# A group's steps of an eight-core decoder layer in another order: carries in front of the next first join, inverse turned behind the second join, solve in front of the turned directions

## The chip, the cores and the metric

One Trainium2 chip, all eight cores of it. Every core computes 128 of the 1024 tokens of one decoder layer and runs the same program on its own data; no core talks to another. The metric is the device time of the slowest core in microseconds (us), as the median over several executions. The engines are TensorE (PE, with its weight loads PEld), VectorE (DVE), ScalarE (ACT), GpSimd (POOL) and the DMA queues issued by SyncE (SP) and ScalarE.

## What is computed

A hybrid decoder layer in float32: differential attention and an RWKV-7 recurrence side by side, gates, an output projection, cross-attention and a SwiGLU network, each with a LayerNorm behind it. The part that matters here is the recurrence of 16 heads of 64 over 1024 tokens:

```python
def step(state, inp):
    r_t, w_t, k_t, v_t, a_t, b_t = inp
    sa = jnp.einsum('bhvk,bhk->bhv', state, a_t)
    state = (state * w_t[:, :, None, :] + sa[..., None] * b_t[:, :, None, :]
             + v_t[..., None] * k_t[:, :, None, :])
    return state, jnp.einsum('bhvk,bhk->bhv', state, r_t)
```

Keys `k`, values `v` and receptance `r` are projections of the tokens (`x @ w_in`) mixed with the token before; `a` is the negative normalised key, `b` that key times a learned rate, `w` the decay.

## The kernel before

A core handles a window that ends with its own 128 tokens. The program runs in three stages: attention, recurrence, and the core's own rows (mixer output, cross-attention, feed-forward). The change lies in the recurrence alone, in `recurrence_stage` (L748).

**How the recurrence is tiled.** Two heads make a pair, eight pairs (`PAIRS`). The window has 16 chunks of 64 tokens; four chunks, two tiles of 128 tokens, make a *group*, so a pair has `G` = 4 groups and the stage has `GROUPS` = 32. Within a chunk the recurrence becomes a triangular system. GpSimd inverts its 16x16 diagonal blocks (they travel through DRAM, `update_maps` stored by ScalarE, gathered and scattered by SP), and TensorE joins blocks to 32 and to 64. Nearly all of these steps are 16 matmuls of 64x64 tiles:

- `join16` (L1275) and `grow16` (L1285): first join, masked by VectorE between them (`joined`, L1990); the sum goes into the inverse on VectorE (L2015).
- `join32` (L1293) and `grow32` (L1316): the same for the second level (L1990, L2032). `grow32` needs the inverse turned by `turn_32` (L1305) and copied by ScalarE (L1704).
- `turn_front` (L1214): six 128x128 transposes of the *next* group's B, K and V, copied to `tokens` by ScalarE (L1699). `key_map` (L1229), masked on VectorE (L1995); `turn_a` (L1241), the turned directions, copied by ScalarE (L1709); `key_values` (L1263), copied by ScalarE (L1722): all for the next group.
- `update_maps` (L1253, 32 matmuls) in every second group, copied (L1668) and stored with two DMAs issued by ScalarE (L1678).
- `solve` (L1325), copied by ScalarE to `from_state_and_values` (QW, L1719); `news_of_values` (L1337), `carries` (L1348), evicted by VectorE (`carry`, L2040), and `news_of_updates` (L1355).
- four `state_step`s (L1413) for the group before, each followed by VectorE's new state (L1985).
- `beside_chain`: the lora products (L1025) or the norms of the next pair's keys (L1051), which write the same PSUM banks as solve.

The front steps write PSUM banks 2 and 3 (`FRONT`), the joins, grow steps, solve and `beside_chain` banks 4 and 5 (`CHAIN`), so each waits until what was there has been read. Every engine has its own instruction stream, written out by hand in a function `group(n)`; semaphores tie them together. TensorE works for group n (back) and for group n + 1 (front) in one `group(n)`.

**Slots.** Between the steps `group(n)` calls `fill_slot(0)` to `fill_slot(8)`. In regular groups (n up to 26) a slot holds one *unit* of the next pair's key or value projection: three 128x128x512 products (L259, L260, L261: high by high, low by high, high by low part). Eight of the nine slots hold one, by `UNIT_SLOTS`. ScalarE and VectorE have `features_in(slot)` with the pair's element-wise work: for example slot 22 (in groups n % 4 == 1) is the square of the keys (L1544), on which the second norm half waits. In the late groups (n from 27) the slots hold products with late weights: each weight tile is loaded by SP, its high part is made by ScalarE (L240) and its low part by VectorE (L246), both for the product two places ahead, and two units are multiplied per slot. Other late slots hold turns and scaling of the memory tokens (L1109, L1611).

**Own groups.** In groups n % 4 == 2 the maps of the core's own tokens (`own_maps_of`, L1368) use the front's banks ahead of `turn_front`, so that the order there is another one.

Of the kernel before, what the change touches and what calls it, by code (L numbers as in the profile page):

```python
# [747 lines left out]
def recurrence_stage(nc, m, d, lora, weights):  # L748
# [16 lines left out]
    with ExitStack() as ctx:  # L765
# [246 lines left out]
        def _(pe):  # L1012
# [153 lines left out]
            UNIT_SLOTS = (1, 2, 3, 4, 5, 6, 7, 8)  # L1166
# [58 lines left out]
            def key_map(n):  # L1225

                pe.wait_ge(tok_out, 2 * n + 2)
                for l, cc, h, tk in tiles_of(n):
                    last = mm(PS[half_of(cc), FRONT + h, l * CHUNK:(l + 1) * CHUNK], K[half_of(h), tk], A[half_of(h), tk],  # L1229
                              start=True, stop=True)  # L1230
                last.then_inc(km_mm, 1)

            def turn_a(n):

                if n:
                    pe.wait_ge(turn32_out, n)
                else:
                    pe.wait_ge(km_out, 1)
# [59 lines left out]
            def turn_32(n):  # L1298

                if n + 1 < GROUPS:  # L1300
                    pe.wait_ge(km_out, n + 2)
# [116 lines left out]
            def group(n):  # L1418
# [11 lines left out]
                if own:  # L1430
                    own_maps_of(n // G)
                    fill_slot(1)
                elif front:
                    turn_front(ahead)
                if back:
                    grow16(n)
                if own:
                    pe.wait_ge(own_out, n // G + 1)
                    turn_front(ahead)
                state_step(n - 1, 0)  # L1440
                if not own:
                    fill_slot(1)
                if back:
                    join32(n)
                if front:
                    key_map(ahead)
                state_step(n - 1, 1)
                fill_slot(2)
                if back:
                    turn_32(n)  # L1450
                state_step(n - 1, 2)
                fill_slot(3)
                if back:
                    grow32(n)
# [4 lines left out]
                state_step(n - 1, 3)  # L1459
                fill_slot(4)  # L1460
                if back:
                    solve(n)
# [4 lines left out]
                fill_slot(5)  # L1467
                fill_slot(6)
                if front:
                    beside_chain(n)  # L1470
                if back:
# [4 lines left out]
                fill_slot(7)  # L1476
                fill_slot(8)
# [28 lines left out]
        def _(act):  # L1506
# [179 lines left out]
            def group(n):  # L1686
# [14 lines left out]
                features_in(1, 2)  # L1701
# [4 lines left out]
                features_in(3)  # L1706
# [10 lines left out]
                if back:  # L1717
                    act.wait_ge(qw_mm, n + 1)
                    a.copy(QW[:, :, :, :].rearrange("p h l n -> p h (l n)"), both(CHAIN, 0, 2 * P)).then_inc(qw_out, 1)  # L1719
# [53 lines left out]
        def _(dve):  # L1773
# [224 lines left out]
            def group(n):  # L1998

                back, front, ahead = n >= 0, n + 1 < GROUPS, n + 1  # L2000

# [20 lines left out]
                if front:  # L2022
                    dve.wait_ge(km_mm, ahead + 1)
                    masked(kmap[:, :, :, :], FRONT, H_STRICT).then_inc(km_out, 1)
                new_state(n - 1, 1)
                features_in(2)
                new_state(n - 1, 2)
# [715 lines left out]
```

## Time and profile before

| | |
|---|---|
| median of 3 executions | 1090.07 us (1087.93 to 1101.75) |
| profiled execution, slowest core | 1081.88 us |
| its span, first to last instruction | 1080.3 us (eight cores: 1072.9 to 1080.3) |
| PE busy in the span | 999.3 us, 92% |
| DVE / ACT / POOL busy | 594.8 / 499.1 / 272.9 us |
| granted clock, mean over the span | 0.981 on this core |

The profile is one execution; all times in it count from the first instruction. The recurrence's groups run from about 346 to 851 us. The length of a matmul is modelled, and neighbours overlap in the record, so the starts are the surer numbers.

### The profile page before, as it was taken

The numbers are of one execution on the slowest core, as the hardware profiler recorded it, in microseconds if no ns is written. First come the engines' busy times: TensorE is split into PE (matmuls) and PEld (weight loads), VectorE is DVE, ScalarE is ACT, GpSimd is POOL, SyncE is SP. The second block draws the span as 40 slices with busy tenths as digits, with TensorE's granted clock in tenths as the row PEclk, the third lists the DMA queues.
The fourth block names the chain that finished last, engine by engine and source line by source line (L and its number), as shares of the span: only waits on it lengthen the run. The fifth ranks groups of instructions, "written<-read, shape, count | busy, mean of one in ns | idle before, by whom it ended". The sixth has DMA issues, their size and how long they took to land. (4 is left out here: it accounts for less than half of the span.)

```text
span 1080.3 us, 29924 instructions; the slowest of 8 cores (1072.9 to 1080.3 us)
## 1 busy us (share of the span) xinstructions
PE 999.3 (92%) x11184; PEld 759.8 (70%) x11184; DVE 594.8 (55%) x980; ACT 499.1 (46%) x793; POOL 272.9 (25%) x687
## 2 busy tenths in 40 slices
PE   7999899999798999999999999999989898879995
PEld 6777667878586777677676767776667776657773
DVE  4121455555363545554554645556775377578886
ACT  4111333443644544353544444444565355457773
POOL 0200100000025555545555445545820000000000
PEclk9999899999899999999999999999999999989998
DMA  8911711101143222122222222224976299669990
GB/s 214 182 40 40 181 39 39 25 17 40 51 119 82 46 41 39 35 36 44 40 42 46 45 44 46 45 44 119 302 190 211 80 306 312 219 213 305 300 330 20
DMA packets 142252, 123.37 MB, mean 114 GB/s; under 512 B 71536, under 2 KB 112256, under 8 KB 142112
## 3 DMA queue, kind: packets, MB, share of 16 engines
q1 hardware_dynamic: 122864, 109.60, 36.9%
q0 software_dynamic: 1920, 6.09, 2.8%
q10 hardware_dynamic: 17328, 5.77, 2.5%
q8 instruction: 93, 1.52, 0.6%
q14 instruction: 47, 0.39, 0.1%
HBM read 114.61 MB, written 6.83 MB: 112 GB/s over the span
## 5 line engine op out<-in xcount | busy, mean ns | idle before, releaser
L259 PE MATMUL PS<-x_high,high 128*128 128x512 f32 (+1 forms) x480 | 201.0, 419 | 3.1 <-DVE low L246 1.6
L261 PE MATMUL PS<-x_high,low 128*128 128x512 f32 (+1 forms) x480 | 180.1, 375 | 0.0
L260 PE MATMUL PS<-x_low,high 128*128 128x512 f32 (+1 forms) x480 | 179.7, 374 | 0.0
L246 DVE TENSOR_TENSOR low<-late_raw,high 128x1024 fp32r<-128x1024 f32 (+1 forms) x105 | 125.4, 1204 | 46.7 <-ACT high L240 45.0
L240 ACT CAST high<-late_raw 128x1024 fp32r<-128x1024 f32 (+1 forms) x105 | 107.2, 1033 | 42.1 <-PE PS L261 39.0
L2119 POOL TENSOR_TENSOR substitution_term<-blocks_inverted,blocks 64x15 f32<-64x15 f32 (+7 forms) x240 | 91.9, 383 | 113.7 <-DMA blocks<-maps_out 81.4
L259 PEld LDWEIGHTS PS<-x_high,high 128*128 128x128 f32 x480 | 90.4, 188 | 30.2 <-issue 10.2
L261 PEld LDWEIGHTS PS<-x_high,low 128*128 128x128 f32 x480 | 90.5, 189 | 17.2
L260 PEld LDWEIGHTS PS<-x_low,high 128*128 128x128 f32 x480 | 90.9, 189 | 8.4
L2121 POOL TENSOR_TENSOR blocks_inverted<-blocks_inverted,substitution_term 64x15 f32<-64x15 f32 (+7 forms) x240 | 86.1, 359 | 34.4 <-POOL substitution_term L2119 0.2
L246 DVE TENSOR_TENSOR low<-raw,high 128x1024 fp32r<-128x1024 f32 (+1 forms) x41 | 49.4, 1207 | 53.2 <-ACT high L240 53.2
L259 PE MATMUL PS<-high,turned_high 128*128 128x512 f32 (+1 forms) x160 | 64.6, 404 | 10.3 <-DVE low L246 5.7
L259 PE MATMUL PS<-high,x_high 128*128 128x512 f32 x144 | 59.1, 410 | 14.0 <-DVE low L246 11.6
L260 PE MATMUL PS<-low,turned_high 128*128 128x512 f32 (+1 forms) x160 | 61.6, 385 | 0.0
L261 PE MATMUL PS<-high,turned_low 128*128 128x512 f32 (+1 forms) x160 | 61.5, 385 | 0.0
L240 ACT CAST high<-raw 128x1024 fp32r<-128x1024 f32 (+1 forms) x41 | 42.0, 1027 | 38.3 <-PE PS L261 25.3
L1985 DVE TENSOR_SCALAR state<-PS,chunk_end_decay 128x64 f32<-128x64 f32 x120 | 33.7, 280 | 47.3 <-PE PS L1413 46.8
L260 PE MATMUL PS<-low,x_high 128*128 128x512 f32 x144 | 58.4, 406 | 0.0
L261 PE MATMUL PS<-high,x_low 128*128 128x512 f32 x144 | 58.0, 403 | 0.0
L2138 POOL TENSOR_TENSOR turned_inverse<-inverse_blocks_by_head,const_sb 128x128 f32<-128x128 f32 x64 | 32.1, 521 | 83.1 <-DMA inverse_blocks_by_head<-blocks_back 70.6
L259 PEld LDWEIGHTS PS<-high,turned_high 128*128 128x128 f32 x160 | 30.4, 190 | 25.3 <-issue 19.4
L1990 DVE TENSOR_TENSOR joined<-PS,const_sb 128x128 f32<-128x128 f32 x64 | 18.5, 289 | 52.1 <-PE PS L1275 40.6
(331 smaller groups left out, 2031.0 us busy)
## 6 DMA issues: line engine op xcount, KB each, us to landing
raw<-in_w_in SPq DMA_DIRECT2D x37, 512.0 KB, 5.4
late_raw<-in_w_ffn_in SPq DMA_DIRECT2D x25, 512.0 KB, 8.0
late_raw<-in_w_in SPq DMA_DIRECT2D x16, 512.0 KB, 12.0
late_raw<-in_w_ckv SPq DMA_DIRECT2D x15, 512.0 KB, 9.0
more_raw<-in_w_ffn_in SPq DMA_DIRECT2D x15, 512.0 KB, 9.1
late_raw<-in_w_ffn_out SPq DMA_DIRECT2D x15, 512.0 KB, 8.0
extra_raw<-in_w_in SPq DMA_DIRECT2D x13, 512.0 KB, 5.6
maps_out<-update_maps ACTq DMA_DIRECT2D x32, 128.0 KB, 2.6
```

Of the source, the lines that this page charges most:

```text
L240: self.nc.scalar.copy(self.parts(n)[0], self.view(self.raw, self.raw_of[n], shape)).then_inc(self.hi_out, 1)
L246: self.nc.vector.tensor_tensor(low, self.view(self.raw, self.raw_of[n], shape), high, ALU.subtract).then_inc(self.lo_out, 1)
L259: mm(out, left[0], right[0], start=start, stop=False, skip_group_check=shared)
L260: mm(out, left[0], right[1], start=False, stop=False, skip_group_check=shared)
L261: return mm(out, left[1], right[0], start=False, stop=stop, skip_group_check=shared)
L1985: v.tensor_scalar(H[:, (c + 1) % 4, :], PS[:, STATE + cc, l * CHUNK:(l + 1) * CHUNK], chunk_end[:, i % 2, c:c + 1], None, ALU.mult).then_i ...
L1990: return v.tensor_tensor(joined[:, :, :, :].rearrange("p h l n -> p h (l n)"), both(CHAIN, 0, 2 * ODD), m.half(H_LEVEL + level).unsqueeze( ...
L2119: chain.link(nc.gpsimd.tensor_tensor(part, inv[:, 0:c, j:j + 1].to_broadcast([CHUNK, c, n]), lt[:, j:j + 1, c:BLOCK].to_broadcast([CHUNK, ...
L2121: ins = nc.gpsimd.tensor_tensor(inv[:, 0:c, c:BLOCK], inv[:, 0:c, c:BLOCK], part, ALU.add)
L2138: ins = nc.gpsimd.tensor_tensor(TH[:, n % 2, cc, :, :].rearrange("p l (b i) -> p l b i", i=BLOCK), src.unsqueeze(2).to_broadcast([P, 2, NB ...
```

## The change

The order of the steps in TensorE's `group(n)` is another one, and ScalarE's and VectorE's orders follow. The carries and updates of group n come at its end, behind slots 7 and 8, directly ahead of the first join of group n + 1. The projection units lie in slots 0 to 7 and not in 1 to 8, so there is one between the first join and `turn_front`. `turn_32` follows `join32`; `key_map` follows `grow32`; `solve` comes ahead of `turn_a` and `update_maps`; slot 5 comes ahead of `key_values`; `beside_chain` ahead of slot 6. Own groups have an order of their own. The waits on the front's banks follow: `turn_32` waits for the tokens, `key_map` for the turned inverse's copy, `turn_a` for the masked key maps. On ScalarE the copy of QW moves ahead of the copy of the turned directions; on VectorE the mask of the key maps moves behind the second addition.

```diff
--- before.py
+++ after.py
@@ -1163,7 +1163,7 @@
                                    (wh[:, 0, halves(half)], wl[:, 0, halves(half)]), k == 0, False)
                 last.then_inc(split.used, 1)
 
-            UNIT_SLOTS = (1, 2, 3, 4, 5, 6, 7, 8)
+            UNIT_SLOTS = (0, 1, 2, 3, 4, 5, 6, 7)
 
             def fill(i, slot):
 
@@ -1225,6 +1225,8 @@
             def key_map(n):
 
                 pe.wait_ge(tok_out, 2 * n + 2)
+                if n:
+                    pe.wait_ge(turn32_out, n)
                 for l, cc, h, tk in tiles_of(n):
                     last = mm(PS[half_of(cc), FRONT + h, l * CHUNK:(l + 1) * CHUNK], K[half_of(h), tk], A[half_of(h), tk],
                               start=True, stop=True)
@@ -1232,10 +1234,7 @@
 
             def turn_a(n):
 
-                if n:
-                    pe.wait_ge(turn32_out, n)
-                else:
-                    pe.wait_ge(km_out, 1)
+                pe.wait_ge(km_out, n + 1)
                 for l, cc, h, tk in tiles_of(n):
                     at_slot = (2 * cc + l) * CHUNK
                     last = mm(PS[half_of(h), FRONT, at_slot:at_slot + CHUNK], A[half_of(h), tk],
@@ -1298,7 +1297,7 @@
             def turn_32(n):
 
                 if n + 1 < GROUPS:
-                    pe.wait_ge(km_out, n + 2)
+                    pe.wait_ge(tok_out, 2 * n + 4)
                 else:
                     pe.wait_ge(carry_out, n)
                 for l, cc, h, tk in tiles_of(n):
@@ -1429,52 +1428,59 @@
                 fill_slot(0)
                 if own:
                     own_maps_of(n // G)
-                    fill_slot(1)
                 elif front:
                     turn_front(ahead)
                 if back:
                     grow16(n)
+                state_step(n - 1, 0)
+                fill_slot(1)
                 if own:
                     pe.wait_ge(own_out, n // G + 1)
                     turn_front(ahead)
-                state_step(n - 1, 0)
-                if not own:
-                    fill_slot(1)
                 if back:
                     join32(n)
+                    if not own:
+                        turn_32(n)
+                state_step(n - 1, 1)
+                fill_slot(2)
+                if own:
+                    turn_32(n)
+                    state_step(n - 1, 2)
+                    fill_slot(3)
+                if back:
+                    grow32(n)
                 if front:
                     key_map(ahead)
-                state_step(n - 1, 1)
-                fill_slot(2)
+                if own:
+                    state_step(n - 1, 3)
+                    fill_slot(4)
+                else:
+                    state_step(n - 1, 2)
+                    fill_slot(3)
                 if back:
-                    turn_32(n)
-                state_step(n - 1, 2)
-                fill_slot(3)
-                if back:
-                    grow32(n)
+                    solve(n)
                 if front:
                     turn_a(ahead)
                 if maps is not None:
                     update_maps(maps, FRONT + 1)
-                state_step(n - 1, 3)
-                fill_slot(4)
-                if back:
-                    solve(n)
+                if not own:
+                    state_step(n - 1, 3)
+                    fill_slot(4)
+                fill_slot(5)
                 if front:
                     key_values(ahead, maps)
                 if back:
                     news_of_values(n)
-                fill_slot(5)
-                fill_slot(6)
                 if front:
                     beside_chain(n)
+                fill_slot(6)
+                fill_slot(7)
+                fill_slot(8)
                 if back:
                     carries(n)
                     news_of_updates(n)
                     if n % G == G - 1:
                         own_reads(n // G)
-                fill_slot(7)
-                fill_slot(8)
 
 
             for u in range(2 * KT):
@@ -1698,12 +1704,15 @@
                         act.wait_ge(tok_turned, 2 * ahead + l + 1)
                         a.copy(tok[:, ahead % 2, l, :, :].rearrange("p a n -> p (a n)"),
                                PS[:, FRONT + l, 0:3 * P]).then_inc(tok_out, 1)
-                features_in(1, 2)
+                features_in(1)
                 if back:
                     act.wait_ge(turn32_mm, n + 1)
                     a.copy(TC32[:, :, :, 0:ODD], both(FRONT, 0, 2 * ODD).rearrange("p h (l n) -> p h l n", n=ODD)
                            ).then_inc(turn32_out, 1)
-                features_in(3)
+                features_in(2, 3)
+                if back:
+                    act.wait_ge(qw_mm, n + 1)
+                    a.copy(QW[:, :, :, :].rearrange("p h l n -> p h (l n)"), both(CHAIN, 0, 2 * P)).then_inc(qw_out, 1)
                 if front:
                     act.wait_ge(at_mm, ahead + 1)
                     a.copy(rhs[:, ahead % 2, :, :, 0:CHUNK],
@@ -1714,9 +1723,6 @@
                 if n > 0 and n % G == 0:
                     copy_y(n // G - 1)
                 features_in(4)
-                if back:
-                    act.wait_ge(qw_mm, n + 1)
-                    a.copy(QW[:, :, :, :].rearrange("p h l n -> p h (l n)"), both(CHAIN, 0, 2 * P)).then_inc(qw_out, 1)
                 if front:
                     act.wait_ge(kv_mm, ahead + 1)
                     a.copy(rhs[:, ahead % 2, :, :, CHUNK:2 * CHUNK], quads(both(FRONT, 0, P))).then_inc(kv_out, 1)
@@ -1998,6 +2004,7 @@
             def group(n):
 
                 back, front, ahead = n >= 0, n + 1 < GROUPS, n + 1
+                own = back and n % G == G - 2
 
                 def features_in(slot):
                     feature_step(*place(ahead, slot))
@@ -2019,19 +2026,22 @@
                 if back:
                     dve.wait_ge(x_mm, 2 * n + 2)
                     join(1).then_inc(x_out, 1)
-                if front:
-                    dve.wait_ge(km_mm, ahead + 1)
-                    masked(kmap[:, :, :, :], FRONT, H_STRICT).then_inc(km_out, 1)
                 new_state(n - 1, 1)
                 features_in(2)
-                new_state(n - 1, 2)
-                features_in(3)
+                if own:
+                    new_state(n - 1, 2)
                 if back:
                     dve.wait_ge(t_mm, 2 * n + 2)
                     at_level = TH[:, n % 2, :, :, ODD:CHUNK]
                     v.tensor_tensor(at_level, both(CHAIN, 0, 2 * ODD).rearrange("p c (l i) -> p c l i", i=ODD), at_level,
                                     ALU.add).then_inc(t_out, 1)
-                new_state(n - 1, 3)
+                if front:
+                    dve.wait_ge(km_mm, ahead + 1)
+                    masked(kmap[:, :, :, :], FRONT, H_STRICT).then_inc(km_out, 1)
+                new_state(n - 1, 3 if own else 2)
+                features_in(3)
+                if not own:
+                    new_state(n - 1, 3)
                 features_in(4)
                 features_in(5)
                 features_in(6)
```

## Rows read from the trace of the kernel before

**Rows 1.** Busy time by stretch (columns: engine busy, clock, DMA share, GB/s)

```profile
360.00:740.00 380.00, 372.72 (x6950) 267.35 (x6946) 205.31 (x479) 169.06 (x316) 197.93 (x530) 1.00 0.24 43
740.00:860.00 120.00, 107.16 (x1513) 86.07 (x1506) 69.10 (x111) 62.89 (x93) 33.71 (x59) 0.97 0.67 195
```

**Rows 2.** Waits of TensorE (in total, times, longest), 360 to 740 us, then 740 to 860 us

```profile
PE PS L1229 <- ACT tokens L1699: 2.1, 7, 0.3
PE PS L1263 <- issue: 1.6, 2, 0.8
PE PS L1337 <- issue: 1.5, 2, 0.8
...
PE PS L1285 <- DVE joined L1990: 2.6, 2, 2.0
PE PS L1316 <- ACT inverse L1704: 1.1, 2, 0.8
PE PS L259 <- ACT in_context_rate L1611: 1.1, 1, 1.1
```

**Rows 3.** Timeline (start, us), TensorE in group 9: maps, unit, solve, values, news, units, norm

```profile
482.58 1.11 PE L1253 MATMUL PS<-B,A 64*64 64x64 f32 x32
...
483.74 0.50 PE L259 MATMUL PS<-x_high,high 128*128 128x512 f32 x1
...
484.63 0.67 PE L1325 MATMUL PS<-a_and_values,turned_inverse 64*64 64x128 f32 x16
...
485.12 0.41 PE L1263 MATMUL PS<-tokens,key_maps 64*64 64x64 f32 x16
...
485.35 0.41 PE L1337 MATMUL PS<-tokens 64*64 64x64 f32 x16
...
485.69 0.50 PE L259 MATMUL PS<-x_high,high 128*128 128x512 f32 x1
...
487.48 0.65 PE L1051 MATMUL PS<-key_direction,const_sb 64*64 64x512 f32 x2
```

**Rows 4.** Timeline, TensorE from group 8 to group 9: last product, join, transposes, grow

```profile
475.85 0.40 PE L261 MATMUL PS<-x_high,low 128*128 128x512 f32 x1
...
476.17 0.43 PE L1275 MATMUL PS<-turned_inverse,update_maps 64*64 64x32 f32 x16
...
476.54 0.33 PE L1214 MATMUL PS<-const_sb,B 128*128 128x128 f32 x1
...
477.35 0.43 PE L1285 MATMUL PS<-joined,inverse 64*64 64x32 f32 x16
```

**Rows 5.** Timeline, TensorE in group 29: last product of a unit, first transpose

```profile
785.88 0.39 PE L261 MATMUL PS<-high,own_x_low 128*128 128x512 f32 x1
...
786.11 0.27 PE L1214 MATMUL PS<-const_sb,B 128*128 128x128 f32 x1
```

**Rows 6.** Timeline, ScalarE in group 9: maps copied, stored, keys squared, QW copied

```profile
483.84 0.59 ACT L1668 COPY update_maps<-PS 128x512 f32<-128x512 f32 x1 [0.61 <-PE PS L1253]
...
484.56 1.26 ACTq L1678 DMA_DIRECT2D maps_out<-update_maps  x2
...
485.92 0.73 ACT L1544 ACTIVATE key_direction<-key,cols_sb 128x512 f32<-128x512 f32 x1 [1.50 <-issue]
...
486.55 0.57 ACT L1719 COPY from_state_and_values<-PS 128x512 f32<-128x512 f32 x1
```

**Rows 7.** Timeline, group 28: key values on TensorE, next high part on ScalarE

```profile
776.83 0.41 PE L1263 MATMUL PS<-tokens,key_maps 64*64 64x64 f32 x16
...
777.88 1.06 ACT L240 CAST high<-late_raw 128x1024 fp32r<-128x1024 f32 x1
```

**Rows 8.** Timeline, group 28 to 29: carry, low part, and the grow step waiting for the mask

```profile
782.96 0.40 DVE L2040 TENSOR_TENSOR carry<-PS,const_sb 128x256 f32<-128x256 f32 x1
...
783.27 1.22 DVE L246 TENSOR_TENSOR low<-late_raw,high 128x1024 fp32r<-128x1024 f32 x1
...
788.90 0.43 PE L1285 MATMUL PS<-joined,inverse 64*64 64x32 f32 x16 [1.98 <-DVE joined L1990]
```

## Prediction

> **What bounds the kernel now.** I read the page first: TensorE is the engine that is busy nearly all the time. The windows then show where there is room. Between 360 and 740 us, where the recurrence's regular groups 1 to 26 lie back to back, TensorE is busy for 372.7 of 380 us; from 740 to 860 us, where the late groups 27 to 31 lie, for 107.2 of 120 us, VectorE for 69.1 and ScalarE for 62.9 [rows 1]. TensorE's own work and its few waits set the end, the granted clock is 1.00 in the first stretch, and nothing in the change removes a matmul. So a reordering can win only waits and switches and lose only new ones. The list of waits names them. In the regular stretch key maps wait 2.1 us in seven own groups for the tokens' copies on ScalarE, and 3.1 us in four groups end with "issue", without a releaser; of the 7.3 us idle that leaves 2.1. In the late stretch 2.6 us go to the first join's mask and 1.1 to the memory's scaling [rows 2]. Busy time is modelled, so I priced steps by starts: from the first matmul of a step to the first of the next.
>
> **The price list.** In group 9: update maps and a state step 1.16, one unit of three projection products 0.89, solve 0.49, key values 0.23 in front of another small step, 0.34 for the same 16 matmuls in front of a unit [rows 3]. Inside a run a product takes 0.23 (785.88 to 786.11) [rows 5], so the second unit of a pair adds 0.69: a pair takes 1.58, and splitting one costs 2 x 0.89 - 1.58 = 0.2 us. The first join takes 0.37, the six transposes of the turned front 0.81 up to the grow step [rows 4].
>
> **Part 1, the slots.** The projection units move from slots 1 to 8 to slots 0 to 7: eight as before. Four stand alone (0 to 3) and two pairs follow (4, 5 and 6, 7), as before with 1 to 4, 5, 6 and 7, 8: no difference. The own groups get slots 0 to 5 alone and one pair: 0.2 us more, seven times, and a switch of the front's transposes less (0.1): 0.1 x 7 = 0.7 us.
>
> **Part 2, a unit behind the first join, carries in front of it.** Small 64x64 steps and 128x128 ones alternate. The front's transposes (B, K, V) are 128x128, and stood between two small steps; now a unit stands ahead of them. A unit followed by them takes 0.23 for its last product [rows 5], against 0.32 in front of a small step (475.85 to 476.17) [rows 4]: 0.09 saved. The updates are now followed by the first join and not by a unit: 0.34 - 0.23 = 0.11 saved [rows 3]. Over 20 groups that aren't own, 0.2 x 20 = 4.0 us. Against it: the norm products of 14 groups stood directly ahead of the carries, and their 64x64 tiles could overlap; now two units stand between them, and nothing bounds that loss but the saving itself. I take 2.0 us saved; the bounds are 0 and 4.0. The Trainium skill ("TensorEngine Tiling (Array Packing)", Key Properties) says that a change of tiling mode drains TensorE; by that rule the number of changes is what counts. The trace agrees: 0.32 against 0.23 for the same product.
>
> The carries' eviction (VectorE, 0.40 us [rows 8]) was covered by two units and a join and is now covered by join and one unit, 1.2 us: enough in a regular group. In exchange the unit covers the first join's mask, so the short lags of grow and second join go: 1.0 us in all, a guess, half of the 2.1 us of idle that have no other name [rows 2].
>
> **Part 3, own groups.** Here the second join and key maps followed the turned directions directly, and key maps waited 0.3 us for the tokens [rows 2]. Now state step 1 and unit 2 stand between: 2.1 us won, against the 0.7 us of part 1. The new lone solve in front of slot 5 leaves the key values' cover at one unit, 0.89, against two copies on ScalarE, QW's (0.57 [rows 6]) and the turned directions', which is smaller: marginal, taken as zero.
>
> **Part 4, the chains inside a group.** The inverse is turned behind the second join and copied under unit 2; grow, key maps, unit 3, solve. The second addition has key maps, a state step and a unit (about 0.23 + 0.23 + 0.89 = 1.35 us) as cover; the masked key maps have step, unit and solve (1.6 us). VectorE's work in between is one operation each of the size of the carry's (0.40). The QW copy goes ahead on ScalarE and is ready some 4 us before the carries. No wait here, and none removed.
>
> **Part 5, the norm in groups n % 4 == 1 (seven of them).** This is the term against the change. ScalarE is one queue: copy the update maps (483.84), issue their two stores (484.56, 1.26 us), square the keys of slot 22 (485.92 to 486.65) [rows 6]. The squares end 4.07 us behind the first update-map matmul (482.58). The norm products need them. Before, they started 4.90 us behind it, held by the QW copy, which ended at 487.12 (two units in a row took 1.79, not 1.58: 0.2 us of wait) [rows 3, 6]. Now solve stands ahead of the maps and only one pair of units ahead of the norm: 1.16 + 1.58 + 0.23 + 0.34 = 3.31 us. The squares arrive 0.75 us later, plus about 0.2 us until a matmul starts (as from 487.12 on): a new wait of 0.95 us, less the 0.2 us that goes: 0.75, of which 0.1 is spare. 0.65 x 7 = 4.6 us lost. The Trainium skill ("PSUM — Partial Sum Buffer", Engine vs sequencer instructions) calls ScalarE's queue strictly first in, first out. By that rule the early QW copy can't help the squares, as they stay behind the stores; the rows show the same order.
>
> **Part 6, the late groups 27 to 31.** Their slots hold products of late weights, each needing a high part (ScalarE, 1.06) and a low part (VectorE, 1.22), two slots ahead [rows 7, 8]. Three things change. (a) ScalarE's high part of slot 5 stands behind the key-value copy, which now waits until unit 5 is done: the high part begins at kv + 1.05 (776.83 to 777.88) and ends at 2.1 [rows 7], the low part by 3.4, while slot 7 is reached at 0.57 + 1.58 = 2.2: up to 1.2 us in groups 27 to 29. (b) In groups 29 and 30 unit 5 waits for the memory's scaling in slot 4 (1.1 us and more [rows 2]); solve, key values and news filled that time and no longer do: about 1.0 us. (c) VectorE's low parts of slots 7 and 8 stand behind the carry, which now waits for products 7 and 8 of TensorE. From the end of the carries: eviction until 0.7, low part until 1.95, next slot 0 reached at 0.6 (updates and join): 1.3 us. But before, VectorE was late there too: carry evicted at 782.96, grow at 788.90 only, with 1.98 us of wait [rows 8]; only the excess counts. I take 1.0 for group 27, 2.0 for 28, 1.5 for 29, 1.0 for 30, and 0.5 for 31, whose carries now stand straight ahead of the last state steps: 6.0 us. Bounds: 0, where existing waits absorb all, and 12: 3 x 1.2 + 2 x 1.0 + 5 x 1.3, all of them at full price. The turned inverse's wait behind the gate's sigmoid (0.8 us, the inverse copy) goes [rows 2]: -0.8.
>
> **Sum.** +0.7 - 2.0 - 1.0 - 2.1 + 4.6 + 6.0 - 0.8 = +5.4, about +5. The profiled execution took 1081.9 us (span 1080.3), so 1087. The median shown is 1090.07, 8.2 above the profile; I add the difference to it: 1095 us.
>
> **Rivals.** *The forecast*, between +1 and +10 us (1091 to 1100): 0.50. *The covers pay* (the other side): the late groups' existing waits absorb part 6 and the norm's wait is met by time won ahead of it. For it: the 1.98 us and 2.6 us of wait that are there already [rows 2, 8]. Price: 0.7 - 4.0 - 1.0 - 2.1 - 0.8 = -7.2, and with half of part 5 -4.9: 1085; it decides once the late groups together lose under 0.6 us, where the sum is zero. 0.27. *Issue gaps move*: the 3.1 us without a releaser lie in the key values or news [rows 2]; another order could lose them or move them. 3 us less or more than the forecast, 1092 or 1098; it is inside the other cases. *Nothing measurable*: each wait moves as far as it was moved: 1090; 0.08. *The late stretch chains up*: (a) and (c) feed each other, as the carry holds low parts and these hold the products that the carries stand behind. 12 instead of 6: 1101, and 1105 if the DMA queue too, whose loads wait for parts used, falls behind by a few us. 0.15.
>
> **Range and chances.** The range takes the covers' case and most of the chain's: 1082 to 1105. About 2% (22 us) is what a measurement of this kernel can tell from no change. Winning 22 us would need more than all waits of both stretches (7.3 + 12.8 = 20.1 us of idle): 0.03 with the spread of the medians (1087.9 to 1101.8). Slower by 22 us needs the late stretch at twice its upper bound: 0.05. Within 2%: 0.92.
>
> **What would show it.** Part 2: from the last updates through the first join no unit, and a unit directly ahead of the front's transposes. Part 3: no wait of key maps on tokens. Part 5: in seven groups an idle of 0.7 to 1 us ahead of the norm, released by the ScalarE square. Part 6: 740 to 860 us longer by 5 to 7 us, with slot-0 and slot-7 products waiting for low parts. The stretch 360 to 740 should keep its length within 2 us. Wrong would be: a new wait per group in every group (carry or tokens), or an own stage that changes its length.

## The result, and the profile after

| | before | after |
|---|---|---|
| median in this comparison | 1095.91 us (1087.93 to 1134.94, 4 executions) | 1122.2 us (1117.05 to 1126.77, 4 executions) |
| ratio after to before | | 1.025, 95% interval 1.0168 to 1.0332 |
| the same kernel once more, below | 1083.37 us | 1102.85 us, ratio 1.0182, interval 1.0167 to 1.0197 |
| profiled execution, span | 1081.88, 1080.3 us | 1117.05, 1115.5 us |

The change makes the kernel slower, by about 1.8%: the interval of the second comparison excludes 1 and lies below 1.02. The forecast was 1095 us with a range to 1105: wrong. The page of the profile after, its first two parts; the clock's row is in tenths of full speed, for 40 slices:

```profile
span 1115.5 us, 29955 instructions; the slowest of 8 cores (1091.0 to 1115.5 us)
...
PE 1021.6 (92%) x11184; PEld 775.4 (70%) x11184; DVE 597.7 (54%) x980; ACT 499.7 (45%) x793; POOL 274.9 (25%) x687
...
PEclk9999899999888888999999999999899999989998
```

VectorE, ScalarE and GpSimd are busy as long as before. The page shows the slowest core, and that core isn't like the others. The list of cores of the same execution (span, mean granted clock), and below it windows of core 6 (PE busy, PEld, DVE, ACT, POOL, granted clock, DMA share, GB/s):

```profile
core 0: 1093.1 us, clock 0.981
...
core 6: 1115.5 us, clock 0.950
```

```profile
280.00:360.00 80.00, 78.31 (x576) 62.52 (x576) 35.53 (x59) 35.86 (x56) 20.40 (x54) 0.81 0.36 85
360.00:440.00 80.00, 79.38 (x1310) 57.09 (x1306) 38.81 (x89) 33.82 (x62) 39.05 (x103) 0.81 0.19 35
```

Core 6 works at a clock of 0.81 in a stretch that begins ahead of the recurrence's first group and that ends near 448 us; core 0 has 1.00 there. All four executions after the change in this comparison had cores at a mean clock of 0.93 to 0.96, in the repeat of the same kernel none had, and executions of the kernel before show such cores too (one of 1160 us, at 0.86), so the 1.0182 of the repeat is what I explain.

The windows that answer to [rows 1] have moved bounds, as the groups now end later (core 0):

```profile
340.00:740.00 400.00, 391.69 (x7230) 279.92 (x7230) 214.97 (x491) 182.19 (x336) 219.42 (x568) 1.00 0.23 43
740.00:860.00 120.00, 97.81 (x1360) 77.02 (x1361) 65.21 (x106) 58.66 (x88) 28.03 (x54) 0.94 0.61 191
```

In the late stretch TensorE is busy for 97.8 us of 120 where it was 107.2, and its clock is 0.94 where it was 0.97. The waits of TensorE on core 0 (in total, times, longest), which answer to [rows 2]; the first line is 357 to 739 us, where it is the only wait, the others are 735 to 865 us. The last line is from the kernel before (core 7, 740 to 860 us), and [rows 2] don't show it:

```profile
PE PS L1051 <- ACT key_direction L1550: 6.2, 7, 0.9
...
PE PS L259 <- DVE low L246: 7.8, 7, 1.6
PE PS L1284 <- DVE joined L1996: 3.5, 2, 1.9
PE PS L259 <- ACT decay_sum L1617: 2.5, 1, 2.5
PE PS L259 <- ACT in_context_rate L1617: 2.2, 1, 2.2
PE PS L259 <- ACT running_decay L1586: 1.5, 1, 1.5
...
PE PS L259 <- DVE low L246: 2.8, 3, 2.0
```

The token wait is gone, the norm's wait is there in seven groups, and in the late stretch projection products wait for low parts (`low`) seven times, 7.8 us, where three such waits of 2.8 us stood before. `decay_sum` and `in_context_rate` are names of a shared buffer that the memory's scaling writes (L1617, before L1611), in groups 29 and 30.

**Where the time lies.** I measured each group from its first join to the next on all eight cores. The table gives means over the cores, in us. "Clock" is the sum of (1 - granted clock) over slices of 1 us in groups 27 to 30: what TensorE loses in slow slices if it is busy in them, so a slight overstatement. "Rest" is the length less that; I call a difference in it waits, though it also holds steps that got longer. The two rows of the change are the same kernel, and so are the last two rows: they show how far two executions differ. The 397.1 of the first holds the slow stretch of two cores; the other six have 394.5.

| kernel | groups 0 to 26 | groups 27 to 30 | clock | rest | 27, 28, 29, 30 |
|---|---|---|---|---|---|
| before | 390.6 | 90.2 | 2.1 | 88.1 | 20.9 23.6 22.7 23.0 |
| the change (first) | 397.1 | 104.5 | 6.4 | 98.1 | 26.3 26.6 25.6 26.1 |
| the change (repeat) | 395.5 | 105.0 | 8.1 | 96.9 | 26.0 26.0 26.2 26.8 |
| `regular_new` | 395.3 | 91.8 | 3.0 | 88.8 | 24.1 23.9 20.9 23.0 |
| `late_new` | 390.2 | 100.4 | 3.6 | 96.8 | 23.2 24.6 26.1 26.5 |
| `late_slot5` | 395.8 | 95.4 | 3.8 | 91.6 | 24.2 23.4 22.9 24.9 |
| `late_carry` | 395.6 | 101.8 | 6.8 | 94.9 | 24.7 25.1 25.4 26.6 |
| `late_both` | 396.0 | 93.8 | 4.0 | 89.7 | 24.1 23.5 22.2 24.0 |
| `slot5_27_28` | 394.8 | 100.2 | 6.0 | 94.2 | 24.0 23.6 26.0 26.6 |
| `late_qw` | 396.0 | 101.2 | 4.9 | 96.3 | 26.0 25.5 25.9 23.8 |
| `store_behind` | 388.6 | 103.3 | 6.8 | 96.5 | 25.7 25.0 26.2 26.4 |
| `before_store` | 387.6 | 90.9 | 3.6 | 87.3 | 20.9 24.6 22.4 23.1 |
| `best` | 389.3 | 91.7 | 4.1 | 87.6 | 22.5 25.0 21.2 23.0 |
| `best_again` | 390.6 | 91.7 | 4.3 | 87.4 | 21.9 25.5 21.3 23.0 |

The change adds 4.9 us in groups 0 to 26 and 14.8 in groups 27 to 30, 19.7 together; the repeat measured 1102.85 - 1083.37 = 19.5. Of the 14.8, 8.8 are waits and 6.0 clock. The first execution of the same kernel has 10.1 and 4.3, so the sum is sure to about half a us and the split only to 1.5 or so. The clock follows the pauses: all 29 slow stretches that the eight cores of the repeat have in these groups begin in or close behind a wait of TensorE of about 1.5 us or more. But a pause isn't always followed by one, as is shown below.

### The profile page after: what moved, and what is told of

Its sections match the earlier page's. It is cut to its first block and busy times, and to the rows that moved or that the text cites. A ratio compares the mean times of both kernels' runs of the same rounds, so it can differ in the third digit from the quotient of the medians.

```text
span 1115.5 us, 29955 instructions; the slowest of 8 cores (1091.0 to 1115.5 us)
## 1 busy us (share of the span) xinstructions
PE 1021.6 (92%) x11184; PEld 775.4 (70%) x11184; DVE 597.7 (54%) x980; ACT 499.7 (45%) x793; POOL 274.9 (25%) x687
## 5 line engine op out<-in xcount | busy, mean ns | idle before, releaser
L259 PE MATMUL PS<-x_high,high 128*128 128x512 f32 (+1 forms) x480 | 206.9, 431 | 3.0 <-DVE low L246 2.1
L261 PE MATMUL PS<-x_high,low 128*128 128x512 f32 (+1 forms) x480 | 184.6, 385 | 0.0
L260 PE MATMUL PS<-x_low,high 128*128 128x512 f32 (+1 forms) x480 | 184.5, 384 | 0.0
L259 PEld LDWEIGHTS PS<-x_high,high 128*128 128x128 f32 x480 | 94.2, 196 | 51.1 <-issue 33.1
L2129 POOL TENSOR_TENSOR substitution_term<-blocks_inverted,blocks 64x15 f32<-64x15 f32 (+7 forms) x240 | 87.9, 366 | 143.8 <-DMA blocks<-maps_out 111.7
L261 PEld LDWEIGHTS PS<-x_high,low 128*128 128x128 f32 x480 | 94.8, 198 | 17.4
L260 PEld LDWEIGHTS PS<-x_low,high 128*128 128x128 f32 x480 | 95.3, 199 | 8.2
L259 PE MATMUL PS<-high,x_high 128*128 128x512 f32 x144 | 59.2, 411 | 14.8 <-DVE low L246 12.4
L2148 POOL TENSOR_TENSOR turned_inverse<-inverse_blocks_by_head,const_sb 128x128 f32<-128x128 f32 x64 | 36.0, 582 | 93.2 <-DMA inverse_blocks_by_head<-blocks_back 81.3
L1715 ACT COPY from_state_and_values<-PS 128x512 f32<-128x512 f32 x32 | 18.7, 585 | 75.8 <-PE PS L1324 75.8
L1705 ACT COPY tokens<-PS 128x384 f32<-128x384 f32 x64 | 27.7, 481 | 52.4 <-PE PS L1214 49.1
```

Of the source, the lines that this page charges most:

```text
L259: mm(out, left[0], right[0], start=start, stop=False, skip_group_check=shared)
L260: mm(out, left[0], right[1], start=False, stop=False, skip_group_check=shared)
L261: return mm(out, left[1], right[0], start=False, stop=stop, skip_group_check=shared)
L1705: a.copy(tok[:, ahead % 2, l, :, :].rearrange("p a n -> p (a n)"), PS[:, FRONT + l, 0:3 * P]).then_inc(tok_out, 1)
L2129: chain.link(nc.gpsimd.tensor_tensor(part, inv[:, 0:c, j:j + 1].to_broadcast([CHUNK, c, n]), lt[:, j:j + 1, c:BLOCK].to_broadcast([CHUNK, ...
L2148: ins = nc.gpsimd.tensor_tensor(TH[:, n % 2, cc, :, :].rearrange("p l (b i) -> p l b i", i=BLOCK), src.unsqueeze(2).to_broadcast([P, 2, NB ...
```

## The experiments

The diffs are against the kernel after, except where they name the one before.

**The change again, `whole`.** No edit.

> The whole change once more, beside the parts. Theory A (late chain): the late groups 27 to 31 lose some 15 us on a core at full clock and the regular ones 4; ratio 1.015 to 1.03. Theory B (rhythm and clock): the new rhythm lets the granted clock fall to about 0.8 on some cores for a long stretch of the regular groups, so that the slowest core loses 10 us more than the cores at full clock. Then every run with the regular order shows it and none without.

1102.85 us against 1083.37, ratio 1.0182 (1.0167 to 1.0197); clocks of 0.972 to 0.980 on all cores, spans 1092.8 to 1101.7. Theory B's stretch at 0.8 isn't there, so it isn't the new rhythm that brings it.

**Which half: `regular_new` and `late_new`.** One takes the new order in groups up to 26, the other from 27 on, with the waits that belong to each.

```diff
+        def new_order(n):
+            return n < 27          # late_new: n >= 27
...
-            UNIT_SLOTS = (0, 1, 2, 3, 4, 5, 6, 7)
+            UNIT_SLOTS = (1, 2, 3, 4, 5, 6, 7, 8)     # late_new alone
...
+                if new_order(n):
...
+                else:
...
```

> Only groups up to 26 in the new order, the late groups 27 to 31 in the old one. Theory A: +4 us (+0.4%), nearly all of it the norm's wait of 0.95 us in seven groups. Theory B: +10 us or more, with a core pair at about 0.8 of the clock between 280 and 450 us.

> Only the late groups 27 to 31 in the new order; regular groups with the old order and the units in slots 1 to 8. Theory A: +13 to +15 us (+1.3%), with TensorE waiting for low parts (L246) six or seven times. Theory B: under +8 us and no long stretch of lower clock.

`regular_new`: 1089.05 us, 1.0044 (1.0024 to 1.0064). `late_new`: 1093.24 us, 1.0093 (1.0074 to 1.0113). The late half is the larger, and the two add to 1.4%, not to 1.8%. The table tells what the rest is. Waits nearly add up: 0.7 and 8.7 us in groups 27 to 30, 8.8 with both. The clock doesn't: 0.9 and 1.5 us, but 6.0 with both (4.3 in the first execution). `regular_new` also lengthens group 27 by 3.2 us, though that group has the old order: what reaches it is the end of group 26. Of the 3.2 us, 0.8 are rest and 2.3 clock. The timeline of `whole` there (core 2; start, length, in brackets the idle time before and what ended it):

```profile
739.34 0.69 DVE L1829 TENSOR_TENSOR B<-in_context_rate,decay_sum 128x512 f32<-128x512 f32 x1 [1.27 <-PE PS L1240]
...
742.12 0.69 DVE L1847 SCALAR_TENSOR_TENSOR key<-in_context_rate,key 128x512 f32<-128x512 f32 x1
...
742.58 0.43 PE L1274 MATMUL PS<-turned_inverse,update_maps 64*64 64x32 f32 x16
742.99 0.42 DVE L2050 TENSOR_TENSOR carry<-PS,const_sb 128x256 f32<-128x256 f32 x1 [0.17 <-DVE key L1847]
743.33 0.68 DVE L1852 TENSOR_TENSOR K<-key,decay_sum 128x512 f32<-128x512 f32 x1
743.56 0.30 PE L1214 MATMUL PS<-const_sb,B 128*128 128x128 f32 x1 [0.55 <-DVE carry L2050]
...
743.93 0.78 DVE L1976 CAST own_x_low<-x_low 128x1024 fp32r<-128x1024 f32 x1
744.63 1.28 DVE L246 TENSOR_TENSOR low<-raw,high 128x1024 fp32r<-128x1024 f32 x1
...
745.83 0.28 DVE L1996 TENSOR_TENSOR joined<-PS,const_sb 128x128 f32<-128x128 f32 x1
...
746.36 0.43 PE L1284 MATMUL PS<-joined,inverse 64*64 64x32 f32 x16 [1.96 <-DVE joined L1996]
```

The first join is issued at 742.58, right behind the carries. VectorE still finishes the pair's features, then the carry, K, a cast and a low part, and reaches the mask only at 745.83. Group 27's slot 0 holds no product that would cover this, and grow waits 1.96 us. VectorE is late because of the first line: it writes the next B only when the turned directions (L1240) are done, and in the new order these stand behind solve. In the kernel before (core 2, first line) B starts without a wait, 5.26 us ahead of the first join at 735.67; in `whole` it starts 3.24 us ahead of it. About 0.7 us of that is the unit that has moved from slot 8 to slot 0: in `best`, where group 26 has the old order but these slots, B starts 4.57 us ahead (mean over the cores). The carry's new place is not the cause: in `late_both` below, which has group 26's carries where they were (core 2, the other two lines), B waits as long, and so does grow:

```profile
730.41 0.72 DVE L1823 TENSOR_TENSOR B<-in_context_rate,decay_sum 128x512 f32<-128x512 f32 x1
...
738.30 0.69 DVE L1836 TENSOR_TENSOR B<-in_context_rate,decay_sum 128x512 f32<-128x512 f32 x1 [1.35 <-PE PS L1240]
...
745.35 0.43 PE L1284 MATMUL PS<-joined,inverse 64*64 64x32 f32 x16 [1.98 <-DVE joined L2003]
```

Group 27 takes 24.1 us there, and 22.5 and 21.9 in `best` and `best_again`, whose group 26 has the old order (with the units in slots 0 to 7 and the stores moved).

**What in the late half: `late_slot5`, `late_carry`, `late_both`.** The first puts slot 5 behind the key values and the news again from group 27 on; the second puts the carries ahead of slots 7 and 8 again from 26 on; the third does both.

```diff
-                fill_slot(5)
+                if n < 27:
+                    fill_slot(5)
                 if front:
                     key_values(ahead, maps)
                 if back:
                     news_of_values(n)
+                if n >= 27:
+                    fill_slot(5)
```

```diff
                 fill_slot(6)
-                fill_slot(7)
-                fill_slot(8)
+                if n < 26:
+                    fill_slot(7)
+                    fill_slot(8)
                 if back:
                     carries(n)
...
+                if n >= 26:
+                    fill_slot(7)
+                    fill_slot(8)
```

> The whole change, but in the groups from 27 on slot 5 stands behind the key values and the news of values again, as before. The whole change cost 1.018 of the time before, some 15 us of it in the late groups. Theory A1 (ScalarE's high parts stand behind the key-value copy, and the waits of slot 5 are no longer filled): 3 x 1.2 + 2 x 1.0 = 5.6 us come back, ratio about 1.013. Rival A2 (the carries' place alone): nothing comes back.

> The whole change, but in the groups from 26 on the carries and updates stand ahead of slots 7 and 8 again, as before; slot 5 stays ahead of the key values. Theory A1: at most 2 us come back. Rival A2 (VectorE's low parts of slots 7 and 8 stand behind the carry, which waits for products 7 and 8): five or six boundaries at 1.3 us, 6 to 8 us come back, ratio about 1.011.

> Both moves back at once in the late groups, the rest as in the whole change. If the two causes add, 12 us come back, ratio 1.006 to 1.008, near the one of the regular groups alone (1.0044). If they are one chain, as the high part, the low part and the carry wait for one another, the gain is less than the sum of the two.

`late_slot5`: 1093.06 us, 1.0105 (1.0037 to 1.0172). `late_carry`: 1106.44 us, 1.0211 (1.0148 to 1.0275). `late_both`: 1092.57 us, 1.008 (1.0037 to 1.0123). Slot 5's place is the main cause: groups 27 to 30 go from 105.0 to 95.4 us, 5.4 us of it waits and 4.3 clock. The carries' place gives 2.0 and 1.3, hardly more than two executions of one kernel differ by, and the whole time can't tell it, as its interval contains 1.0182. It takes from the waits for low parts, 4.7 us instead of 7.6, and gives some of it back: the one at the start of group 28 grows from 1.6 to 2.5 us and the mask's of group 29 from 1.7 to 2.2 (means over the cores). Both together take 7.2 us of waits, about the sum of the two (7.4), and 4.1 of clock. How slot 5 does it, in group 28 of `whole` (core 2):

```profile
787.16 0.46 PE L1262 MATMUL PS<-tokens,key_maps 64*64 64x64 f32 x16
...
787.75 0.37 ACT L1728 COPY a_and_values<-PS 128x256 f32<-128x256 f32 x1 [1.79 <-PE PS L1262]
...
788.01 2.95 ACT L240 CAST high<-late_raw 128x1024 fp32r<-128x1024 f32 x3
...
789.17 2.36 DVE L246 TENSOR_TENSOR low<-late_raw,high 128x1024 fp32r<-128x1024 f32 x2 [1.88 <-ACT high L240]
790.54 0.47 PE L259 MATMUL PS<-high,own_x_high 128*128 128x512 f32 x1 [1.09 <-DVE low L246]
```

ScalarE's high part of a product two slots on stands in its queue behind the key-value copy, which now waits until slot 5 is done: idle 1.79 us, then the high part at 788.01, the low part behind it, and slot 7 at 790.54, where slot 6's second unit had begun at 788.60 and would have been done some 0.8 us later. In the waits of `late_slot5` (core 2, 735 to 865 us) the low parts are down to three, the mask is as it was, the scaling less:

```profile
PE PS L259 <- DVE low L246: 4.4, 3, 1.7
PE PS L1284 <- DVE joined L1999: 4.4, 3, 1.9
PE PS L259 <- ACT in_context_rate L1620: 1.5, 1, 1.5
PE PS L259 <- ACT decay_sum L1620: 1.4, 1, 1.4
```

**Slot 5 in two groups: `slot5_27_28`.** It was meant to part my (a), the high part, from (b), the unfilled wait of groups 29 and 30.

```diff
-                fill_slot(5)
+                if n not in (27, 28):
+                    fill_slot(5)
...
+                if n in (27, 28):
+                    fill_slot(5)
```

> The whole change, with slot 5 behind key values and news in groups 27 and 28 alone. It parts the 10 us that slot 5's place cost in all late groups. If high parts behind the key-value copy are the cause (a), groups 27 and 28 get 1.2 us shorter each, and 2 us more for the unfilled wait in 27: 4.4 us. If the unfilled waits of memory scaling in 29 and 30 are the cause (b), these two groups keep 25.4 and 27.8 us and the ratio stays above 1.013.

1101.95 us, 1.0138 (1.0077 to 1.0199); the interval contains 1.0182, so the groups have to tell. Groups 27 and 28 are 2.0 and 2.4 us shorter than with the change, 29 and 30 by 0.2 each: 4.8 of the 9.6 us of slot 5 in all. The groups don't part (a) from (b), though, as 27 and 29 have both. The waits do (means over the cores, `whole` against `late_slot5`): for (a) the three waits for low parts ahead of slot 7 in groups 27, 28 and 29, 1.1 us each, are gone, 3.3 in all. For (b) the waits of slot 5 fall from 1.4 to 0.8, 2.2 to 1.5 and 2.6 to 1.4 us in groups 27, 29 and 30, 2.5 in all, and key values wait 0.7 us more in group 30.

**The scaling behind two copies: `late_qw`.** In group 30 slot 5 of `whole` started 4.73 us after the memory's turns (832.56), where before it was 3.35. This kernel puts ScalarE's slot 4 ahead of the copies of QW and of the turned directions, from group 27 on.

```diff
                 features_in(2, 3)
+                if n >= 27:
+                    features_in(4)
                 if back:
                     act.wait_ge(qw_mm, n + 1)
...
-                features_in(4)
+                if n < 27:
+                    features_in(4)
```

> The whole change, but in the groups from 27 on ScalarE does slot 4's work ahead of the copies of QW and of the turned directions. In the trace of the whole change, unit 5 of group 30 starts 4.7 us behind the memory's turns, against 3.4 before; theory A3 says that these two copies (0.57 and 0.37 us), which wait for solve and turned directions, now stand ahead of the scaling on ScalarE. If so, group 30 gets 1 to 1.5 us shorter and group 27 (logarithm and exponential behind maps and stores) 1.4: 2.5 to 3 us in all, ratio 1.015. Rival: the scaling itself sets it, nothing changes.

1099.81 us, 1.0131 (1.0088 to 1.0174). Group 30 goes from 26.8 to 23.8 us. `whole`, group 30 on core 2, then its windows (columns as above):

```profile
833.56 0.67 PE L1324 MATMUL PS<-a_and_values,turned_inverse 64*64 64x128 f32 x16
...
834.35 0.59 ACT L1715 COPY from_state_and_values<-PS 128x512 f32<-128x512 f32 x1 [1.93 <-PE PS L1324]
834.83 0.38 ACT L1718 COPY a_and_values<-PS 128x256 f32<-128x256 f32 x1
835.09 1.95 ACT L1617 ACTIVATE decay_sum<-PS,cols_sb 128x256 f32<-128x256 f32 x4
837.29 0.55 PE L259 MATMUL PS<-mem_turned_high,high 128*128 128x256 f32 x1 [2.60 <-ACT decay_sum L1617]
```

```profile
834.00:836.00 2.00, 0.69 (x26) 0.55 (x16) 0.00 (x0) 1.65 (x4) 0.00 (x0) 1.00 0.75 225
836.00:838.00 2.00, 0.71 (x3) 0.74 (x4) 0.00 (x0) 1.04 (x3) 0.00 (x0) 0.65 0.30 119
838.00:840.00 2.00, 2.00 (x11) 1.90 (x9) 0.00 (x0) 0.00 (x0) 0.00 (x0) 0.50 0.03 8
840.00:842.00 2.00, 2.00 (x37) 1.76 (x37) 0.00 (x0) 1.05 (x2) 0.00 (x0) 0.50 0.00 0
842.00:844.00 2.00, 2.00 (x13) 2.00 (x13) 1.63 (x2) 1.98 (x3) 0.00 (x0) 0.64 0.00 0
```

And `late_qw`, the same place (core 2), timeline and windows:

```profile
831.61 0.67 PE L1324 MATMUL PS<-a_and_values,turned_inverse 64*64 64x128 f32 x16
831.78 1.93 ACT L1617 ACTIVATE decay_sum<-PS,cols_sb 128x256 f32<-128x256 f32 x4 [1.31 <-PE PS L1109]
...
833.59 0.60 ACT L1717 COPY from_state_and_values<-PS 128x512 f32<-128x512 f32 x1
833.96 0.36 PE L259 MATMUL PS<-mem_turned_high,high 128*128 128x256 f32 x1 [1.22 <-ACT decay_sum L1617]
```

```profile
832.00:834.00 2.00, 0.78 (x29) 0.67 (x21) 0.00 (x0) 2.00 (x5) 0.00 (x0) 1.00 0.60 162
834.00:836.00 2.00, 2.00 (x40) 1.87 (x44) 0.00 (x0) 0.46 (x2) 0.00 (x0) 1.00 0.41 156
```

The scaling starts at 835.09 behind two copies in one, at 831.78 in the other. That is 1.38 us of wait. The clock makes more of it: with a wait of 2.60 us TensorE falls to 0.50, the 1.2 GHz level, has it at 838 to 842 us and stands below 1.00 until some time between 842 and 844, while it works without a pause; after a wait of 1.22 us it keeps 1.00. Seven of `whole`'s eight cores have such a slow stretch at the wait of 2.60 us, none of `late_qw`'s at the one of 1.22. Five of eight have one at the wait of 2.17 us for the scaling in group 29. Over the eight cores 3.2 of the 3.8 us that `late_qw` wins in groups 27 to 30 are clock, 2.1 of them in group 30. The wait is the one that `late_slot5` shortens too, to 1.4 us, so the gains of the two kernels overlap. The Trainium skill ("TensorE: Matmul & The Clock Gate", HAM oscillation — how this bites in real kernels) says that a wait long enough makes the array's clock fall and the next work start slow; these windows show it for the wait of 2.60 us.

**The stores: `store_behind` and `before_store`.** Part 5 says that the norm waits behind the stores' issue on ScalarE. Both kernels move `store_maps` behind slot 4's features, the first in the new order, the second in the kernel before.

```diff
                     copy_maps(maps, FRONT + 1)
-                    store_maps(maps)
                 if n > 0 and n % G == 0:
                     copy_y(n // G - 1)
                 features_in(4)
+                if maps is not None:
+                    store_maps(maps)
```

> The whole change, with one move on ScalarE: the two stores of the update maps are issued behind slot 4's feature work, so that the keys' square no longer stands behind 1.26 us of issuing. If the norm's wait comes from there, as forecast, it goes: seven times 0.9 us, some 6 us less than the whole change, unless the later store makes the blocks' inversion late. Rival: the square waits for VectorE's mixing of the keys and not for the queue; then nothing changes.

> The order of before, untouched, with the stores of the update maps behind slot 4's feature work and nothing else. The norm waited 0.2 us for the copy of QW there; with the square ahead of the stores that wait stays or shrinks: 0 to 1.5 us less, ratio 0.999 to 1.000. Rival: the store's delay of 0.7 us reaches the first join through GpSimd: slower.

`store_behind`: 1094.85 us, 1.0103 (1.008 to 1.0125). `before_store`: 1086.63 us, 0.9965 (0.9927 to 1.0004). ScalarE in the kernel after (core 0), then in `store_behind` (core 2), both in group 9:

```profile
484.30 1.27 ACTq L1684 DMA_DIRECT2D maps_out<-update_maps  x2
...
485.67 0.72 ACT L1550 ACTIVATE key_direction<-key,cols_sb 128x512 f32<-128x512 f32 x1 [1.50 <-issue]
...
486.64 1.08 PE L1051 MATMUL PS<-key_direction,const_sb 64*64 64x512 f32 x4 [0.88 <-ACT key_direction L1550]
```

```profile
480.47 0.73 ACT L1550 ACTIVATE key_direction<-key,cols_sb 128x512 f32<-128x512 f32 x1
...
480.71 1.27 ACTq L1684 DMA_DIRECT2D maps_out<-update_maps  x2
```

The wait of the norm is gone from `store_behind`'s list in the regular stretch, and groups 0 to 26 take 388.6 us instead of 395.5. In the old order groups 0 to 26 win 3.0 us, 1.9 of it in the seven groups n % 4 == 1, where two units had waited up to 0.3 us; the interval contains 1. With the stores moved in both, these groups take 387.6 us in the old order and 388.6 in the new: without the norm's wait the new order still gains nothing there.

**A kernel of the good parts: `best`, `best_again`.** The new order up to group 25, the stores moved, the old order from 26 on, the units in slots 0 to 7 throughout. The second is the same kernel once more, with more executions.

```diff
+        def new_order(n):
+            return n < 26
```

> Groups up to 25 in the new order with the stores of the update maps behind slot 4's feature work; groups 26 to 31 in the order of before. From the lengths of groups in the traces so far (n % 4 = 1: 14.15 against 14.45 us; n % 4 = 0: 13.97 against 14.15; the others equal) 3 to 4 us less than before, ratio 0.997. Rival: the store that comes later delays the blocks' inversion on GpSimd and the first join waits for it; then no gain.

> The new order in groups up to 25 with the stores moved, the order of before from group 26 on, once more with more rounds: the first comparison gave 1.0021 with an interval over 1. By the groups' lengths in its trace it is 3 us shorter at group 27; expected ratio 0.997.

1085.7 us, 1.0021 (0.9997 to 1.0045), and 1090.59 us, 1.0045 (1.0008 to 1.0082). Both were expected at 0.997, and both missed: the second interval lies above 1. Without its late groups and without the norm's wait the new order has no gain that could be measured.

## Why the prediction was wrong

**The step that failed most is part 6: it left out the clock, and it took the waits too low.** It said 6.0 us for the late groups, 12 at most, and 5.2 with the -0.8. Groups 27 to 30 lost 14.8, 9.6 more. The waits were 8.8 (10.1 in the first execution), inside the bounds; the other 6.0 (4.3) were the clock, which no term held. I had read 0.97 in the late window [rows 1] and not asked which pauses made it so, nor how many new pauses would do the same. **The second is the savings of parts 1 to 3:** -4.4 forecast, about +0.3 measured, 4.7 of the 14.3 us by which the sum of +5.4 fell short of 19.7. The per-group sizes were off most at the edges: 1.0 for group 27 measured 5.1, 1.0 for group 30 measured 3.8; 2.0 and 1.5 for 28 and 29 measured 2.4 and 3.5.

- **(a) and (b)**, slot 5: at full price 3.6 + 2.0 = 5.6; measured 5.4 of waits, and 4.3 of clock. The mechanism and its full price were right; I had discounted the price for waits that exist already, where nothing absorbed it.
- **(c)**, the carries: 1.3 x 5 with only the excess counted; measured 2.0 of waits and 1.3 of clock, so most of it was absorbed, as the discount had it.
- **Missed in group 27:** the turned directions of group 26 come later and hold VectorE's B for 1.3 us, ahead of a slot 0 that covers nothing; 3.2 us, shown by `regular_new`. Part 3 had moved these directions behind solve and not asked who waits for them. That the carry isn't the cause is shown by `late_both`; no run moves the directions alone.
- **Missed in group 30:** the QW copy, which I called early and harmless in part 4, stands ahead of the memory's scaling. I had followed the moved copy up to TensorE's use of it, and not asked what stands behind it on ScalarE in a late group.
- **The -0.8:** the wait on the inverse's copy is gone, but solve now waits 0.6 us for `turned_inverse` in group 29, and a state step of group 30 waits 0.9 us for VectorE (core 0), which no term had.

**Parts 2 and the join lags**: forecast -3.0. The six groups n % 4 == 3, which have no norm, gained 1.3 us together, 0.2 each as priced. In the other fourteen the gain is given back: the norm, carries and updates took 1.47 us in group 9 with their small tiles interleaved and take 1.62 apart (1.46 and 1.65 in group 8). That loss was named, and taken too low. The guess of 1.0 us for shorter lags doesn't show in the lengths. What remains is -1.3 + 0.3 in the groups n % 4 == 0 and 0.6 in n % 4 == 1 beside the norm's wait: -0.4.

**Parts 1 and 3**: forecast -1.4. The wait on the tokens is gone, as said, but the seven own groups are 0.8 us longer in all: in group 10 (means over the cores) the two joins went from 1.01 to 0.71 us, but state steps from 0.83 to 1.05, units from 6.75 to 6.87, turned directions from 0.49 to 0.57 and key maps from 0.42 to 0.49. Removing a wait of 0.3 us did not shorten the group.

**Part 5**: forecast 0.95 us of wait, net 4.6 us. The list shows 6.2 us in seven waits. By starts (core 0), the news in front of the norm took 1.29 us in group 9 of `whole` and 0.34 in group 11, which has no norm: 0.95, less the 0.30 that a pair of units had waited before (1.88 for 1.58), times seven, is 4.6. Mechanism and size were right, and `store_behind` shows the cause. That the size fits so well is in part luck: the 0.2 us that I put between the QW copy's end and the matmul is 0.36 in the rows named (487.12 to 487.48).

**Part 4**: no new wait in the regular chain, right for TensorE's list; wrong for the QW copy, above.

**Rivals.** The late stretch that chains up was priced at 1101 to 1105, with 0.15, and is the nearest to what happened. But the waits of (a) and (c) add, within what two executions differ by, and feed no chain; what came on top was the clock. Slower by over 2% had 0.05; the second comparison stays below it. That bound asked for the late stretch at twice its upper bound, and so held no term for a stretch that pays for its waits twice.

## What to carry to other kernels

Follow a moved step on every queue that holds it, and at the seams, where the next group's slots have other contents: 3.2 of the 14.8 us came from the last group with the old contents. For each step that moves back, ask which engine may not overwrite its inputs until it is done. Where TensorE's granted clock in a stretch is below 1.00, give each new wait a second term, for the time at half clock that may follow (here 6.0 or 4.3 us beside 8.8 or 10.1 of waits), and look for the pauses in front of the slow slices. A wait removed in front of one small step is gained only if the steps behind it get no longer.

## What the runs showed that I had not expected

Two waits of 1.22 and 2.60 us at the same place differ by more than their 1.38 us: after the longer one, sets of three projection products start 0.64 us apart (838.07 to 838.71) instead of 0.35 (834.39 to 834.74). And the same wait doesn't always bring the clock down: 2.60 us did on seven cores of eight, 2.17 us on five; what decides it stays open.
